# First weights of the gate stage held back until the last gathered rows, eight row buffers to the end

**Profiler page.** One profiled execution on the slowest core, in us unless ns is written; L12 is line 12 of the kernel. 1 busy time (PEld: TensorE's weight loads), 2 busy tenths in 40 slices (PEclk: granted clock), 3 DMA queues, 4 the chain that ended last, 5 costly groups with the idle time before them and its releaser, 6 DMA issues.

```text
span 2455.2 us, 19571 instructions
## 1 busy us (share of the span) xinstructions
PE 2123.2 (86%) x7564; PEld 1357.0 (55%) x7564; DVE 1407.9 (57%) x1842; ACT 649.0 (26%) x922; POOL 670.5 (27%) x523
## 2 busy tenths in 40 slices
PE   8998979888887877777777787779999899999999
PEld 6876864444432332222332332227888788888887
DVE  4577685667586579454454444445555655744453
ACT  5354531112111110100010000004533443633432
POOL 0000044545454465544544544430000000000000
PEclk9999989999998999999999999999999999999999
DMA  7442579999999999999999999993465444455553
GB/s 273 163 154 89 185 298 408 413 422 421 422 421 421 421 422 418 422 422 421 421 422 422 421 421 422 421 399 124 177 212 193 166 169 172 155 205 190 190 180 143
DMA packets 105356, 751.23 MB, mean 306 GB/s; under 512 B 11952, under 2 KB 11952, under 8 KB 14384
## 3 DMA queue, kind: packets, MB, share of 16 engines
q0 software_dynamic: 73728, 536.90, 52.7%
q1 hardware_dynamic: 29376, 207.63, 23.6%
q10 hardware_dynamic: 2160, 5.45, 0.6%
HBM read 747.84 MB, written 2.10 MB: 305 GB/s over the span
## 4 chain that ended last, share of the span: by engine, by line
PE 53%; DMA 35%; DVE 6%; issue 2%; POOL 2%; ACT 1%; ACTq 0%; SPq 0%; DVEq 0%; POOLq 0%
PE ps L354 37%; DMA W<-in_expert_v,idx 24%; PE ps L741 12%; DMA raw<-in_expert_v,idx 4%; DMA raw<-in_expert_u,idx 2%; DMA W<-in_expert_u,idx 2%; DMA xT_rows<-in_expert_u,idx 1%; DMA wlo_row<-in_expert_v,idx 1%; DVE wlo L1371 1%; PE ps L375 1%; POOL W L307 1%; DVE W L1753 1%; DVE xT_rows L1753 1%; ACT whi L919 1%; DMA whi_row<-in_expert_u,idx 1%
## 5 line engine op out<-in xcount | busy, mean ns | idle before, releaser
L354 PE MATMUL ps<-whi,xT 128*128 128x512 f32 x2544 | 615.9, 395 | 12.0 <-ACT whi L919 10.6
L741 PE MATMUL ps<-W 128*128 128x512 f32 x1024 | 477.5, 610 | 147.6 <-DMA W<-in_expert_v,idx 120.6
L1371 DVE TENSOR_TENSOR wlo<-raw,whi 128x2048 fp32r<-128x2048 f32 x195 | 445.5, 2288 | 274.0 <-ACT whi L919 273.8
L354 PEld LDWEIGHTS ps<-whi,xT 128*128 128x128 f32 x2544 | 480.3, 190 | 116.0 <-issue 6.5
L919 ACT ACTIVATE whi<-raw 128x2048 fp32r<-128x2048 f32 x195 | 372.3, 1914 | 469.5 <-PE ps L354 270.0
L1753 DVE CUSTOM_DVE_ANT_0 W<-W 128x2048 f32<-128x2048 f32 x128 | 293.3, 2291 | 295.1 <-DMA W<-in_expert_u,idx 294.9
L741 PEld LDWEIGHTS ps<-W 128*128 128x128 f32 x1024 | 188.2, 192 | 426.8 <-issue 384.9
L354 PE MATMUL ps<-wlo,xT 128*128 128x512 f32 x1272 | 316.5, 391 | 9.3 <-DVE wlo L1371 9.3
L741 PE MATMUL ps<-raw,W 128*128 128x512 f32 x536 | 252.2, 614 | 65.4 <-DMA raw<-in_expert_v,idx 62.9
L354 PEld LDWEIGHTS ps<-wlo,xT 128*128 128x128 f32 x1272 | 239.5, 189 | 60.6 <-DVE wlo L1371 10.9
L307 POOL DMA_INDIRECT W<-in_expert_v,idx x132 | 189.3, 1434 | 276.8 <-PE ps L741 262.4
(11 more groups left out here) (312 smaller groups left out, 1709.2 us busy)
## 6 DMA issues: line engine op xcount, KB each, us to landing
raw<-in_weights SPq DMA_DIRECT2D x196, 1024.0 KB, 4.9
W<-in_expert_v,idx POOLq DMA_INDIRECT x132, 15.8
h<-in_x SPq DMA_DIRECT2D x8, 256.0 KB, 6.3
W<-in_expert_u,idx POOLq DMA_INDIRECT x128, 16.5
out<-h ACTq DMA_DIRECT2D x8, 256.0 KB, 2.8
raw<-in_expert_u,idx POOLq DMA_INDIRECT x69, 14.7
raw<-in_expert_v,idx POOLq DMA_INDIRECT x67, 15.8
W<-in_pool_op ACTq DMA_DIRECT2D x1, 1024.0 KB, 5.1
```

Source lines behind the costliest of these rows:

```text
L354: return pe.matmul(ps[:, (banks_of(b) if bank is None else bank) + t, 0:cols_n], x[:, q0 + qn * 4 + k, s], w_[:, cs], start=start, stop=stop)
L741: m = pe.matmul(ps[:, (4 if t == 0 else 0) + b, :], diag[:, i % DIAGS, :], slots[SLOT_OF[n]][:, b * NC:(b + 1) * NC], start=(i % ROWS_OF_T ...
L1371: v.tensor_tensor(lo, raw[:, RAW_OF[c], :], hi.bitcast(F32), ALU.subtract).then_inc(sem["lo_done"], 1)
```

**Starting point.**

| what | value |
| --- | --- |
| profiled execution, its own time | 2456.61 us |
| its span | 2455.2 us |
| TensorE busy | 2123.2 us (86%) |
| VectorE / ScalarE / GpSimd busy | 57% / 26% / 27% |
| row gathers | 73728 packets, 536.90 MB, 52.7% of the 16 DMA engines' span |
| weights and other plain loads | 29376 packets, 207.63 MB, 23.6% |
| a weight chunk, issue to landing (median) | 4.9 us |
| a row into `raw`, issue to landing (median) | 14.7 us (`u`), 15.8 us (`v`) |
| chain that ended last | PE 53%, DMA 35%, DVE 6%, issue 2%, POOL 2%, ACT 1% |

**Task.**

```python
def peer(xn, ...):                      # per token: 128 experts chosen
    act = jax.nn.gelu(jnp.einsum('tkd,td->tk', expert_u[ib], xb))
    return jnp.einsum('tk,tkd->td', act * gb, expert_v[ib])

h = h + peer(rms_norm(h, ffn_norm_gain), w_pq, sub_k1, sub_k2, expert_u, expert_v)
gate = jax.nn.sigmoid(rms_norm(h, ple_norm_gain) @ w_ple_gate)      # 2048 x 2048
h = h + gate * (p @ w_ple_proj)
```

**Patch.** Chunk 60, and with it every later one, is not issued before row 510 (the last but one) has landed. Its split, and that of chunk 61, move behind the last row, as do all products with them: tile 0's products with chunk 60 stand between the first two transposes of tile 1 and tile 1's own products, and chunk 61 becomes an ordinary step for both tiles. From row 280 on, eight buffers go round to the last row (before: eight, then six for the last 16 rows), and their order is shifted so that row 280 goes into buffer 2, row 281 into buffer 3, and rows 282 to 285 into buffers 10 to 13. Row 278 is the last one in buffer 2 before that, row 279 the last one in buffer 3.

```diff
-LAST_ROWS = 16
+NEAR_END = len(ROW_ORDER) - 2
...
 def slot_of_row(n):
-    last = n - (len(ROW_ORDER) - LAST_ROWS)
     if n < FEW_ROWS:
         return (0, 1, 2, 3, 8, 9)[n % 6]
-    if last >= 0:
-        return (10, 11, 12, 13, 0, 1)[last % 6]
     if n >= LATE_ROWS:
-        return (10, 11, 12, 13, 0, 1, 2, 3)[(n - LATE_ROWS) % 8]
+        return (2, 3, 10, 11, 12, 13, 0, 1)[(n - len(ROW_ORDER)) % GR]
     return (n - FEW_ROWS + 4) % GR
...
                     sp.wait_ge(sem["lo_done"], RAW_BEFORE[c] + 1)
+                if c == C_GATE:
+                    row_landed(sp, NEAR_END)
                 if c == TWO_RAW.stop:
                     for slot in (2, 3):
                         slot_left(sp, slot)
...
# TensorE
                     gate_turn(0, (i - 160) // 4)
-                if i in (200, 202, 204, 206, 208, 210):
-                    gate_part((i - 200) // 6, 0, (i - 200) // 2 % 3)
 
             pe.wait_ge(sem["peer_in"], 7)
             gate_turn(1, 0)
             pe.wait_ge(sem["peer_in"], 8)
             gate_turn(1, 1)
-            for qn in range(2):
-                gate_part(qn, 1, 0)
-                gate_part(qn, 1, 1).then_inc(sem["hi_used"], 1)
-                gate_turn(1, 2 + qn)
-                gate_part(qn, 1, 2).then_inc(sem["used"], 1)
+            for part in range(3):
+                gate_part(0, part)
+            gate_part(1, 0)
+            gate_part(1, 1).then_inc(sem["hi_used"], 1)
+            gate_turn(1, 2)
+            gate_part(1, 2).then_inc(sem["used"], 1)
+            gate_turn(1, 3)
             for n in range(4):
-                for qn in range(2 if n == 0 else 0, 4):
+                for qn in range(1 if n == 0 else 0, 4):
...
# ScalarE, behind its loop over the picks
-                if i in (104, 110):
-                    split(60 + (i - 104) // 6)
-
-            for part in range(4):
-                gate_entry(1, part)
+
+            split(C_GATE)
+            gate_entry(1, 0)
+            gate_entry(1, 1)
+            split(C_GATE + 1)
+            gate_entry(1, 2)
+            gate_entry(1, 3)
...
# VectorE: the same as on ScalarE, with
-                if i in (114, 120):
-                    split(60 + (i - 114) // 6)
```

More of the change, by code:

```diff
@@ L688, in gate_turn, with gate_part @@
                 m.then_inc(sem["turned"], 1)
[L690 to L693, removed]
+            def gate_part(t, part):
+                s = slice(t * 128, (t + 1) * 128)
+                hi, lo = whi[:, BUF_OF[C_GATE], :], wlo[:, BUF_OF[C_GATE], :]
+                pe.wait_ge(sem["turned_lo"], 8 * E_PLE + 4 * t + 1)
                 if part < 2:
-                    pe.wait_ge(sem["hi_done"], c + 1)
+                    pe.wait_ge(sem["hi_done"], C_GATE + 1)
                     for k in (2 * part, 2 * part + 1):
                         cs = slice(k * NC, (k + 1) * NC)
-                        pe.matmul(ps[:, 4 + t, :], xh[:, qn * 4 + k, s], hi[:, cs], start=(qn == 0 and k == 0), stop=False)
-                        m = pe.matmul(ps[:, 4 + t, :], xl[:, qn * 4 + k, s], hi[:, cs], start=False, stop=False)
+                        pe.matmul(ps[:, 4 + t, :], xh[:, k, s], hi[:, cs], start=(k == 0), stop=False)
+                        m = pe.matmul(ps[:, 4 + t, :], xl[:, k, s], hi[:, cs], start=False, stop=False)
                 else:
-                    pe.wait_ge(sem["lo_done"], c + 1)
+                    pe.wait_ge(sem["lo_done"], C_GATE + 1)
                     for k in range(4):
-                        m = pe.matmul(ps[:, 4 + t, :], xh[:, qn * 4 + k, s], lo[:, k * NC:(k + 1) * NC], start=False, stop=False)
+                        m = pe.matmul(ps[:, 4 + t, :], xh[:, k, s], lo[:, k * NC:(k + 1) * NC], start=False, stop=False)
                 return m
```

**Predicted.** The prediction took the row stream, with DMA engines full at 422 GB/s, to bound the kernel where the change acts. Its terms, -14.9 + 4.5 + 1 + 1 - 0.5 = -8.9 us, led from 2455.7 to 2447 us, range 2441 to 2453.

**Effect.** The kernel needs nearly the same time, 0.37% less.

The changed kernel takes 2445.89 us (median of 8 runs, 2444.40 to 2448.64) against 2455.70 us before (8 runs, 2451.46 to 2457.87): a ratio of 0.9963, 95% interval 0.9952 to 0.9974, or 9.8 us by the medians. The profiled execution took 2446.66 us, its span is 2445.2 us, 10.0 us under the span before.

The account below looks back on a forecast made before the run.

Parts of the forecast that it names:

- Six loads no longer among the rows: Expert-row stream: chunks 60 to 65 no longer load among the rows; 6 x 2.5 = 14.9 us less, all on the path.
- The stall at row 280: Row stream: row 280 must wait for row 278, so the queue runs dry, again for row 281; 4.5 us more.
- The last row shares the engines with the new loads: End of the row stream: loads issued behind row 510 share the DMA engines with row 511; 1 us more.
- The way from the last row to the full pace of the gate stage: Behind the last row's product: 17 us estimated, 1 more than 16; 24 more matmuls, 5.5 us, partly in what were gaps.
- Eight buffers at the end: Last rows of the stream: eight row buffers at the end give back perhaps 0.5 us.

**Why the prediction was right, and which terms were off.**

In what follows a row is one gather of 1.05 MB, and a chunk is one weight load of 1.05 MB; the gate stage takes chunks 60 to 75. The prediction said 2447 us; 2445.89 us was measured, 9.8 us less than before where 8.9 us were forecast. Shown by the runs, the main cause is this: the gather of the expert rows is bound by the DMA engines at 422 GB/s, and every weight chunk of 1.05 MB that is loaded among the rows pushes the last row back by some 2.5 us. With four of the six early chunks (62 to 65) held back and nothing else changed the kernel took 2444.63 us against 2456.55 us, and its last row's product started at 1650.4 us instead of 1660.5 us. The mechanism of the two large terms was right. That the total came within 1.1 us is in part luck: two small terms were wrong, and the terms as the traces have them add up to 2.5 us more gain than the forecast had.

**Six loads no longer among the rows, forecast at 14.9 us less.** Right in mechanism and nearly in size. The four late ones gave 10.1 us by themselves. The two early ones gave 5.6 us between rows 136 and 200: that stretch took 165.4 to 165.6 us in the three traces with the loads (mean 165.5) and 159.1 to 160.4 us in the four without (mean 159.9). No run holds back the early two alone; but the engines move 421 GB/s in this stretch before and after, and at that rate two chunks take 5.0 us. The other 0.6 us is less than the spread of the four traces. In the kernel before, `v` rows came 10 us apart while the late chunks were loaded and 5 us apart otherwise, that is, both queues got about half. The Trainium skill, page "DMA: Bandwidth & Descriptors", section "Queues, rings and completion order", says that each engine goes round its queues packet by packet; the trace agrees with it by these 10 and 5 us.

**The stall at row 280, forecast at 4.5 us more.** Right in mechanism, a little small: 5.2 us. The new buffer order gives row 280 the buffer of row 278, issued two places before it. Row 280 was therefore issued at 1065.2 us, 19 us after row 278, as forecast, and the engines moved 82 and 94 GB/s in the 8 us up to 1068 us. With 24 rows in other buffers between, the kernel took 2440.59 us, a ratio to the kernel before of 0.9936 (0.9923 to 0.9950) where the changed kernel has 0.9963 (0.9952 to 0.9974); the stall put alone into the kernel before made it 3.6 us slower, and 5.2 us more passed between rows 278 and 400 in its trace. This is the part of the change that works against it: a third of what the loads gave back.

**The last row shares the engines with the new loads, forecast at 1 us more.** This step failed: no such cost is seen. VectorE took rows 510 and 511 at 1645.74 and 1648.19 us, 2.45 us apart, the usual pace, although the loads were issued at 1645.8 us. The two queues' own bytes say why. From 1646 to 1647 us the gather still moved 0.32 MB and the loads 0.04 MB; in the next half microsecond it was 0.05 and 0.07 MB, and then the gather was done. The loads began to flow when the last row was nearly in.

**The way from the last row to the full pace of the gate stage, forecast at 1 us more.** This is the step that missed its sign: it became 0.6 us shorter. From the last row's product to chunk 63 it was 23.3 us before and 22.7 us after, and 22.4 us in two variants of the changed kernel. The 5.5 us of products that moved behind the last row were counted right, but they fill what were gaps, and they keep the clock. Before, TensorE stood still between short pieces, the granted clock was 0.83 in the 20 us from 1660 us, the first eight gate products took 0.63 us each, and chunk 62 took 5.43 us for 16 products. After the change, the granted clock was 1.00 from 1650 to 1700 us, a gate product took 0.39 us, and chunk 62 took 3.79 us. The slow clock had cost about 3.2 us by these rows (1.6 us in the first eight products, 1.6 us in chunk 62); the other 2.9 us are idle time that is gone. Where the old arrangement was kept and only four loads were held back, chunk 62 took 5.52 us, so it is the arrangement that keeps the clock, not the earlier time.

**Eight buffers at the end, forecast at 0.5 us less.** About right: 0.3 us against the six of before under the same loads (52.9 against 53.2 us from row 496 to the last row's product).

**What the sum did not hold.** With the terms as the traces have them, -10.1 - 5.6 + 5.2 - 0.6 - 0.3, the sum is -11.4 us: 1.6 us more than the median says. In the first trace of the changed kernel 12.7 us had been gained by chunk 64, and 2.8 us were lost again near 1955 us, in the second block, where the granted clock fell to 0.55 for 5 us. In another execution of the same kernel the same instructions ran at 1.00. Of seven traces two show such a fall there (2.8 and 1.5 us). Both are among the four of kernels with all six loads moved, none among the three others; that is too few to say whether the change makes such a fall more frequent, and the rival stands that it does and so takes back a part of the gain. Executions also differ in the first 136 rows, which the change does not touch: row 136 was issued between 692.7 and 697.0 us. This rest stays open.

**What to carry to other kernels.**

Where a stream of transfers fills the DMA engines and bounds the kernel, every other load in it costs the time of its bytes, 2.5 us a chunk here; put such a load where the engines have room, even if its split and its products then stand behind the stream. When buffers change their order, look up for each transfer who had its buffer last and how many transfers ago: one transfer that waits for the one issued two places before it emptied the queue here, and cost 5.2 us. Work moved behind a wait may cost less than its length, if it fills gaps in which TensorE would stand still and lose its clock.

**What the hardware showed that was not expected.**

Row 280 met a queue that had run dry, so its way can be followed alone. Its instruction on GpSimd began at 1065.17 us. The windows behind it in the changed kernel, with GB/s as the last number:

```profile
1065.00:1066.75 1.75, 1.64 (x4) 0.87 (x5) 0.00 (x0) 0.24 (x1) 0.94 (x1) 1.00 0.00 0
1066.75:1068.00 1.25, 1.25 (x4) 0.57 (x3) 0.00 (x0) 0.00 (x0) 0.00 (x0) 1.00 0.83 151
1068.00:1070.25 2.25, 0.79 (x2) 0.00 (x0) 0.00 (x0) 0.00 (x0) 0.94 (x1) 1.00 0.90 382
1070.25:1070.50 0.25, 0.00 (x0) 0.00 (x0) 0.00 (x0) 0.00 (x0) 0.20 (x1) 1.00 0.01 0
```

The two windows in the middle hold 1.05 MB, exactly the row. Its first bytes moved 1.6 us after the start of the instruction, at a slow pace at first, and VectorE began on the row at 1070.70 us, some 0.5 us behind the last bytes. The Trainium skill, page "DMA: Bandwidth & Descriptors", section "Anatomy of one DMA — SWDGE (gpsimd) path", has a fixed cost of about 2.0 us per such DMA, most of it at the completion; the sum of 2.1 us agrees, but here the larger part lies ahead of the first bytes, and the measurement decides for this gather.

The stall cost less than the bytes that did not flow. From 1600 us on the changed kernel had 19.70 MB of rows left to move, and the kernel with 24 rows in other buffers, which has no stall, 16.29 MB. The difference is 8.1 us of stream at 421 GB/s, yet its last row's product started only 4.7 us earlier (1643.6 against 1648.3 us). Without the stall the flow faded from 377 to 16 GB/s between 1637 and 1640 us, while the last rows were still awaited; with it the flow was full to about 1647 us. A likely reading is that a row lands with the slowest of its 16 engines, and that the stall lets the slow ones catch up; no view here tells the engines apart, so this is not shown.

TensorE's granted clock in one and the same stretch of code differed between executions: 0.55 in the 5 us from 1952 us in the first trace, 1.00 in the matching 5 us from 1953.8 us in the other, behind idle times that agree to 0.02 us (1.74 and 1.76, 2.15 and 2.15, 0.78 and 0.78 us). In the first 16 products took 5.11 us, in the other 3.91 us.
